# First block's experts: two loads of the second set into areas outside the ring, two of the third set into the ring slots they leave

## The diff under test

The gate-up weights of the first pair of the second set (experts 4 and 5) go to two areas outside the ring: `kept1[0]` is the whole of `xT_or_o`, issued once the router's product is done (`lgT1_mm`), and `kept1[1]` the arena's first 4096 columns, issued once the rows are stored (`x_stored`). Ring slots 1 and 2, when the first set has used them, take the gate-up weights of the third set's first pair; from there on these two slots run one set ahead of the other four. TensorE's code of the second set stands in a copy of its own that reads `kept1`; the counts of landings that the later sets wait for are one less for slots 1 and 2.

```diff
@@ -321,6 +321,7 @@
         row_gate = area(14304, NE1)
+        kept1 = [split(x_sb[:, :], k=K), split(area(0, SLOT_COLS), k=K)]
         vals = area(10240, NE1 * T * 4)
         y_rows = split(area(0, 2 * T * D), t=T)
         place = area(10752, 128)
@@ -441,6 +442,7 @@
         gathered, scattered = ([sig(f"{n}{i}") for i in range(2)] for n in ("gathered", "scattered"))
         y_in = [Signal(s.sem, 0, 32) for s in x_in]
         next_round = sig("next_round")
+        kept1_in = [sig(f"kept1_in{i}") for i in range(2)]
         layer_done = sig("layer_done")
         cols_ready = sig("cols_ready", 1)
         second_in, ukv_in = sig("second_in", 16), sig("ukv_in", 32)
@@ -527,16 +529,24 @@
             for s, kind, e in SET1[4:]:
                 load(s, kind, e, 0)
 
-            def next_set(run, e4):
-
-                for s, kind, e in SET1:
+            def next_set(run, e4, slots=SET1):
+
+                for s, kind, e in slots:
                     if kind == "gu":
                         sp.wait_ge(ex1["gu"].sem, ex1["gu"].at((run - 1) * 2 + (e // 2 + 1)))
                     else:
                         sp.wait_ge(ex1["dn"].sem, ex1["dn"].at((run - 1) * 4 + (e + 2)))
                     load(s, kind, e, e4)
 
-            with sp.Fori(1, RUNS1) as e4:
+            sp.wait_ge(lgT1_mm.sem, 1)
+            sp.dma_start(kept1[0], w_gu1[:, 4]).then_inc(kept1_in[0].sem, 16)
+            sp.wait_ge(x_stored.sem, 16 * T)
+            sp.wait_ge(r1_v.sem, r1_v.at(K // 2))
+            sp.dma_start(kept1[1], w_gu1[:, 5]).then_inc(kept1_in[1].sem, 16)
+            next_set(1, 2, SET1[:2])
+            next_set(1, 1, SET1[2:])
+            next_set(2, 2, SET1[2:])
+            with sp.Fori(3, RUNS1) as e4:
                 next_set(e4, e4)
             sp.wait_ge(places1.sem, 1)
             n_rounds = sp.value_load(rounds_i[0:1, 0:1], min_val=1, max_val=S // C)
@@ -1030,7 +1040,7 @@
                         mm = pe.transpose(bank[half][:, c * P:(c + 1) * P], xg[q][:, k::K], ident)
                     mm.then_inc(turned_x.sem, 1)
 
-            def pair1(run, e4, q, first, last):
+            def pair1(run, e4, q, first, last, own):
 
                 X = ex1
                 it = run * 2 + q
@@ -1038,12 +1048,17 @@
                 s_gu, s_dn = [SET1[3 * q + i][0] for i in range(2)], SET1[3 * q + 2][0]
 
                 def landed(s):
-                    pe.wait_ge(landed1[s], (run + (BEFORE1[s] + 1)) * 16)
+                    before = BEFORE1[s] + 1 - (s in (1, 2) and not first)
+                    pe.wait_ge(landed1[s], (run + before) * 16)
 
                 pe.wait_ge(X["xs"].sem, it + 1)
-                for s in s_gu:
-                    landed(s)
-                columns(bank[2], [[(xs[:, k, C * j:C * j + C], slot[s_gu[j]][:, k, :]) for k in range(K)]
+                for i in range(2):
+                    if own:
+                        pe.wait_ge(kept1_in[i].sem, 16)
+                    else:
+                        landed(s_gu[i])
+                w_gu = kept1 if own else [slot[s] for s in s_gu]
+                columns(bank[2], [[(xs[:, k, C * j:C * j + C], w_gu[j][:, k, :]) for k in range(K)]
                                   for j in range(2)]).then_inc(X["gu"].sem, 1)
                 if not last:
                     list_rows(it + 2, e + 4, q)
@@ -1062,9 +1077,9 @@
                                                ring[:, s_dn * SLOT_COLS + (2 * j + c) * D + 512 * half:][:, 0:512])
                                               for c in range(2)] for j in range(2)]).then_inc(X["dn"].sem, 1)
 
-            def four_experts(run, e4, first=False, last=False):
+            def four_experts(run, e4, first=False, last=False, own=False):
                 for q in range(2):
-                    pair1(run, e4, q, first, last)
+                    pair1(run, e4, q, first, last, own and not q)
 
             def round1(run0):
 
@@ -1072,7 +1087,9 @@
                     list_rows(run0 * 2 + q, 2 * q, q)
                 turn_tokens(run0, 0)
                 four_experts(run0, 0, first=isinstance(run0, int))
-                with pe.Fori(1, RUNS1 - 1) as e4:
+                if isinstance(run0, int):
+                    four_experts(run0 + 1, 1, own=True)
+                with pe.Fori(2 if isinstance(run0, int) else 1, RUNS1 - 1) as e4:
                     four_experts(run0 + e4, e4)
                 four_experts(run0 + (RUNS1 - 1), RUNS1 - 1, last=True)
 
```

## What the kernel has to compute

```python
def hierarchical_moe(h, w_group, b_group, w_expert, b_expert, w_gate_up, w_down):
    t = h.reshape(B * S, D)                                    # 512 x 1024
    g_logits = (t @ w_group + b_group)                         # router: 4 groups
    e_logits = jnp.einsum('td,gde->tge', t, w_expert) + b_expert   # and 8 experts in each
    ...                                                        # top 1 group, top 2 experts, gates
    for g in range(N_GROUPS):
        gu = jnp.einsum('td,edf->tef', t, w_gate_up[g])        # 1024 -> 2*256 for each expert
        a, b = gu[..., :EXPERT_FF], gu[..., EXPERT_FF:]
        act = jax.nn.silu(a) * b * gate[:, g, :, None]
        y = y + jnp.einsum('tef,efd->td', act, w_down[g])      # 256 -> 1024
```

## Where the time went without the edit

| what | value |
|---|---|
| median of 3 runs | 2215.4 us (2215.3 to 2216.49) |
| the profiled execution, its own time | 2216.0 us |
| its span | 2213.9 us |
| mean granted TensorE clock | 0.958 of full speed |
| PE busy / DVE busy / ACT busy | 2013.5 / 629.4 / 414.0 us |
| chain that ended last | PE 76%, DMA 13%, DVE 5% |
| DMA ring<-in_w_gate_up in that chain | 6% of the span |
| moved over the span | 580.03 MB, mean 262 GB/s |

### Its profile

One profiled execution on the slowest core, in us unless ns is written; L12 is line 12 of the kernel. 1 busy time (PEld: TensorE's weight loads), 2 busy tenths in 40 slices (PEclk: granted clock), 3 DMA queues, 4 the chain that ended last, 5 costly groups with the idle time before them and its releaser, 6 DMA issues.

```text
span 2213.9 us, 22977 instructions
## 1 busy us (share of the span) xinstructions
PE 2013.5 (91%) x8764; PEld 928.8 (42%) x8764; DVE 629.4 (28%) x1241; ACT 414.0 (19%) x860; POOL 242.5 (11%) x291
## 2 busy tenths in 40 slices
PE   8999778887199999699999999999999699999997
PEld 3444343333134545344444444345544344444442
DVE  3125411110524463511111111253654311111113
ACT  1033012111111452101111111212631011111112
POOL 5004011110203042000000000021340000000000
PEclk9999979999599999799999999999999799999999
DMA  9031359999422110279999999723102399999996
GB/s 350 20 135 59 133 205 426 429 421 375 181 76 73 67 34 2 99 325 431 431 431 431 431 431 431 299 84 95 31 6 86 143 429 431 432 431 432 432 431 290
DMA packets 72309, 580.03 MB, mean 262 GB/s; under 512 B 10176, under 2 KB 14336, under 8 KB 39216
## 3 DMA queue, kind: packets, MB, share of 16 engines
q1 hardware_dynamic: 58608, 547.64, 59.3%
q0 software_dynamic: 12544, 27.26, 4.1%
q10 hardware_dynamic: 1088, 4.19, 0.5%
HBM read 571.32 MB, written 12.58 MB: 264 GB/s over the span
## 4 chain that ended last, share of the span: by engine, by line
PE 76%; DMA 13%; DVE 5%; issue 2%; ACT 1%; POOL 1%; SPq 0%; DVEq 0%; POOLq 0%; ACTq 0%
PE bank L809 29%; PE bank L900 27%; DMA ring<-in_w_gate_up 6%; PE bank L934 4%; PE bank L843 3%; PE bank L893 3%; DMA ring<-in_w_up 2%; PE bank L875 2%; PE bank L854 2%; DMA ring<-in_w_down 2%; PE bank L830 2%; PE bank L952 1%; DMA arena<-rows_x,arena 1%; DMA arena<-in_rpb 1%; PE bank L917 1%
## 5 line engine op out<-in xcount | busy, mean ns | idle before, releaser
L900 PE MATMUL bank<-ring,arena 128*64 128x512 f32 x3072 | 668.4, 593 | 7.1 <-DVE arena L1582 2.8
L900 PEld LDWEIGHTS bank<-ring,arena 128*64 128x64 f32 x3072 | 216.7, 137 | 442.4 <-issue 423.3
L893 PE MATMUL bank<-ring,arena 128*64 128x512 f32 x768 | 184.1, 633 | 37.6 <-DMA ring<-in_w_gate_up 26.0
L809 PE MATMUL bank<-xT_or_o,ring 128*128 128x512 f32 (+1 forms) x480 | 208.2, 592 | 0.0
L809 PE MATMUL bank<-ring,xT_or_o 128*128 128x512 f32 (+1 forms) x512 | 207.7, 566 | 0.0
L1609 DVE TENSOR_TENSOR arena<-arena,bank 128x512 f32<-128x512 f32 x32 | 22.0, 688 | 608.4 <-PE bank L900 608.4
L809 PE MATMUL bank<-arena 128*128 128x128 f32 (+4 forms) x1228 | 174.9, 299 | 5.5 <-DVE arena L1576 4.8
L809 PEld LDWEIGHTS bank<-arena 128*128 128x128 f32 (+1 forms) x1228 | 150.9, 197 | 46.7 <-issue 42.6
L809 PEld LDWEIGHTS bank<-ring,xT_or_o 128*128 128x128 f32 x512 | 97.0, 190 | 107.3 <-issue 89.9
L809 PEld LDWEIGHTS bank<-xT_or_o,ring 128*128 128x128 f32 (+1 forms) x480 | 88.5, 185 | 117.2 <-issue 116.7
L893 PEld LDWEIGHTS bank<-ring,arena 128*64 128x64 f32 x768 | 62.7, 145 | 147.5 <-issue 146.4
(11 more groups left out here) (270 smaller groups left out, 1613.9 us busy)
## 6 DMA issues: line engine op xcount, KB each, us to landing
ring<-in_w_down SPq DMA_DIRECT2D x80, 2048.0 KB, 17.1
ring<-in_w_gate SPq DMA_DIRECT2D x64, 2048.0 KB, 18.7
ring<-in_w_up SPq DMA_DIRECT2D x64, 2048.0 KB, 21.7
ring<-in_w_gate_up SPq DMA_DIRECT2D x32, 2048.0 KB, 20.6
ring<-in_w_in SPq DMA_DIRECT2D x8, 2048.0 KB, 20.8
ring<-in_w_out SPq DMA_DIRECT2D x6, 2048.0 KB, 20.7
arena<-rows_y ACTq DMA_DIRECT2D x4, 1024.0 KB, 8.1
ring<-in_w_in SPq DMA_DIRECT2D x2, 1664.0 KB, 18.4
```

What stands on the lines that cost most here:

```text
L809: mm = pe.matmul(o, lhs, rhs, start=(i == 0), stop=(i == len(pairs) - 1))
L893: mm = pe.matmul(o[C * n:C * n + C, :], lhs, rhs, start=(i == 0), stop=(i == len(pairs) - 1))
L900: mm = pe.matmul(o[C * half:C * half + C, :], lhs[k], krows[s0 + part][:, k - 4 * part, half * 512:(half + 1) * 512], start=(k == 0), stop ...
```

## Measured

New time over old: 0.9964, so close to no change.

| | median us | runs | ratio to the kernel before |
|---|---|---|---|
| kernel before | 2215.43 (2214.66 to 2216.96) | 7 | |
| changed kernel | 2207.7 (2205.61 to 2211.25) | 7 | 0.9964, 95% interval 0.9953 to 0.9976 |
| changed kernel, a second time | 2208.48 (2204.06 to 2211.52) | 8 | 0.997, 95% interval 0.9959 to 0.998 |

The change takes off 7.7 us, and 6.6 us in the repetition. The prediction's sum was 9.8 us.

What follows compares the result with a forecast made beforehand. Weight transfers were taken to bound the first block's experts: 2215.4 - 9.8 = 2205.6 us, put at 2206 for what the ends lose. Range 2203.5 to 2210.5 us, 8 in 10; faster by over 0.2% 0.91.

Steps and rivals of the forecast that it cites:

- The transfers set the pace at the first block's experts, and 4.19 MB less are worth 9.8 us: First block's experts, about 310 to 536 us: weight transfers set the pace; 4.19 MB at 428 GB/s is worth 9.8 us.
- The two loads land unseen in the router's chain: Router's chain after 267.7 us: engines 40% busy for 10 us, idle 10 more, so the copies should land unseen.
- TensorE catches up by 2.7 us a pair: First block's last six sets: gathers alone 14.1 us a pair against 16.8 by transfers; four pairs win the 9.8 us.
- The slots still come free before the queue runs dry: First block's experts: each load is issued several transfers ahead, so the queue stays filled; no time of its own.
- a way to no gain at all: First block's experts: TensorE frees slots late, queue runs dry, gathers come later; 2217 us; slower 0.02, within 0.2% 0.07.

## Looking back

### Why the range held and the sum was 2 to 3 us too large

The main cause: two weight transfers of 2.097 MB left a stretch in which the DMA queue sets the pace. With both of them issued inside that stretch and the order of the slots kept, the kernel took 2216.51 us, nothing left of the gain; with only one taken out it took 2209.93, 5.2 us less than the kernel before beside it (2215.1). One transfer at the stretch's 428 GB/s is 4.9 us. What the gain of 6.6 to 7.7 us lacks of two transfers, 9.8 us, is the time for which the queue ran dry where the two were left out.

- *The transfers set the pace at the first block's experts, and 4.19 MB less are worth 9.8 us.* The mechanism and the price of a byte held: 5.2 us measured for half of the bytes, and 5.3 to 6.0 us for 2.097 MB added where the queue is full. With both loads ahead the kernel gained 7.7 and, repeated, 6.6 us.
- *The two loads land unseen in the router's chain.* Held. They filled the 20 us from 270 to 290 with 429 and 265 GB/s, and the first gather began 28.56 us after the start of the router's product, before the change 28.54. Not foreseen: the second of them was issued at 282.74 us, 12.3 us behind the first, because the row stores it waits for slowed down beside the first load (13.5 to 20.5 us to landing, before 13.9 to 15.4). The last store landed by 282.7 us, still 9 us ahead of the first gather, and the second load took 7.3 us to landing, 37 us before its first use (at 327.48 us).
- *TensorE catches up by 2.7 us a pair.* Held in kind. With gathers alone a pair took 325.19 - 311.19 = 14.0 us, and the chain returned to the gate-up loads at 376 us instead of 347 (in the second profile at 405). TensorE waited 8 times for such a load, 19.7 us in all, in place of 10 times and 26.0 us.
- *The slots still come free before the queue runs dry.* This is the step that failed. Leaving out a pair of loads after the second set's first product leaves the queue with six transfers issued between 307.27 and 328 us, 29.4 us of work at 428 GB/s, and nothing until 341.5, when the next slot comes free. The engines fell to 273 GB/s at 340 us and moved 1.26 to 1.4 MB less by 360 us, which is 2.9 to 3.3 us at the full rate. With a useless transfer of 2.097 MB put just there the kernel took 2210.74 us, with the same one put into the full queue 2213.73: about 3.0 us (1 to 5 by the spread of the runs) of the dip could be had for nothing. 9.8 less 3.0 is 6.8 us, against the measured 6.6 and 7.7. The prediction argued from the depth of the queue in a steady set; in this place the queue had begun empty at 307 us. That its youth is the reason is not shown, since a pair of loads left out late, from a queue long full, let it run dry as well.

The prediction named a way to no gain at all: TensorE, behind its loads, frees slots late, the queue runs dry, gathers come later, and everything is given back at 2217 us. Only the dry queue came true, at 3 us in place of 11. TensorE was not late: the slot that ends the gap came free 78.1 us after the start of the router's product, the same slot before the change after 78.7, and the first gather was as early as before. The queue ran dry because two transfers fewer were in it. The measured time lies in the predicted range although this step missed, because the range reached 4.5 us above the forecast and the step was worth 3.

With the two areas outside the ring used for every second set, so that a pair of loads is issued at the place of the dip too, the kernel took 2208.71 us beside 2208.48 for the changed kernel: the dip went and a larger one came near the end (234 GB/s from 504 to 520 us). Whether a schedule exists that has neither was not tried.

The rate that prices everything has a bound in the Trainium skill, "DMA: Bandwidth & Descriptors", section "Where 436 GB/s comes from": sixteen ports give 435.2 GB/s. The trace agrees with it, 428 GB/s over a whole set; stretches of 5 us read up to 442 GB/s (335 to 340 us before the change), but at a busy share of 1.05, so they are too short to test it. The same section says that for transfers from HBM to SBUF about 358 GB/s binds, and next to it that a 16 MB transfer measured 425. The trace of this one core is with the second: 426 to 428 GB/s of mostly such transfers were held for 34 us.

### What to carry to other kernels

A transfer moved out of a saturated stretch is worth its bytes divided by the rate there, but only as long as the queue stays filled at the place where it is now missing. Look for that place in the issue times: add up the transfers issued before it and see whether their time at the full rate reaches to the next issue. Here a gap opened 33 us into the stretch (273 GB/s), and in another schedule, where the pair was left out late, a larger one near its end (234 GB/s). Price such a gap by putting a useless transfer into it and the same one elsewhere: the difference is what the gap costs, up to the transfer's own length, with both kernels otherwise alike. An early load that shares the engines with a store delays what waits on that store, so check that chain's slack too.

### What the runs showed of the hardware

Stores issued by GpSimd and a load issued by SyncE slowed each other: with a 2.097 MB load beside them the four 512 KB stores of the rows took up to 20.5 us to landing, before 15.4, and the load took 11.2 us, where the next one, issued when the stores had landed, took 7.3. The Trainium skill, "DMA: Bandwidth & Descriptors", section "Issuing engines are not separate DMA queues", says that transfers of different issuers run on the same 16 engines and interleave; these landings agree.

Single executions of one kernel spread by more than the effects in question, 2204.06 to 2211.52 us for the changed kernel, and the stages ahead of the router alone differed by 3.2 us between its two profiles (263.39 and 260.18 us). A difference of 3 us is to be read from medians and from stretches of the trace, not from one span against another.
